# Six of the eight branch blocks of each merge as three pairs of seven half-size products

## The chip, the cores and the metric

The kernel runs on one core of a Trainium2 chip. The metric is the device time of one execution in microseconds, lower is better. Five engines take part: TensorE (matmuls, PE in the profile, PEld its weight loads), VectorE (DVE), ScalarE (ACT), GpSimd (POOL), and SyncE (SP), which issues all transfers between main memory and the on-chip memory. They run side by side and wait for each other by counting semaphores.

## The reference

One layer of an encoder step, in float32, for 512 prompt tokens and 8 x 16 sample tokens (640 in all), model width 1024:

```python
xn = rms_norm(x, p['norm_mix_pre'])
z = xn @ p['w_in']                       # q/k/v, forget, RG-LRU, GLA, and 3 x 1024 merge gates
...
branches = jnp.stack([y_fox, y_lru, y_gla], axis=2)             # three branches, 1024 wide each
proj = jnp.einsum('btnc,ncd->btnd', branches, p['w_branch'])    # a 1024x1024 weight per branch
gates = jax.nn.sigmoid(mg).reshape(B, T, N_BRANCH, D_MODEL)
mix = jnp.sum(gates * proj, axis=2) @ p['w_out']
x = x + rms_norm(mix, p['norm_mix_post'])
hn = rms_norm(x, p['norm_mlp_pre'])
u = jnp.square(jax.nn.relu(hn @ p['w_up'])) @ p['w_down']
x = x + rms_norm(u, p['norm_mlp_post'])
```

The change is in the lines `proj`, `gates` and the sum in `mix`: the merges. The attention heads, the RG-LRU, GLA and the MLP are computed as before.

## The kernel before

Activations lie with the features on the 128 partitions (8 tiles `k`) and the 640 tokens along the free axis, in two halves of 320 (`HT`). Each operand is kept as two parts: `hi`, the value rounded to the matmul's float32 format, and `lo`, the remainder. A product is three matmuls: hi x hi, hi x lo, lo x hi. `XH`/`XL` are the normed input, `YH`/`YL` the current branch's output.

Weights stream in blocks of 128 output features, numbered by `Lin(b)`. For each block SyncE loads 512 KB into `raw[b % 2]`, ScalarE copies it to `WH` (`hi`), VectorE subtracts to get `WL` (`lo`), and TensorE does 48 matmuls of 128x320 (`block`, L654): 24 for token half `h = 0` into the accumulator bank `Z[0]`, then 24 for `h = 1` into `Z[1]`. `z_done[h]` counts finished halves, `z_free[h]` counts halves that have been read; a half of block `b` starts only when the same half of block `b - 1` has been read.

A merge `r` (0 after the attention heads, 1 after the RG-LRU, 2 after GLA) has 16 blocks: eight gate blocks (weights of `w_in`, input `X`) and eight branch blocks (weights of `w_branch[r]`, input `Y`). Two gate blocks come first, then the first branch block (`late_block`, L865, which starts with the tiles of `Y` that are ready early), and from there gate and branch blocks alternate. A gate block is read by ScalarE (`gate`, L1358: tanh), a branch block by VectorE (`add`): one multiplication by the gate (L2009), which frees the bank, and one operation that adds the result into `MIX` (L2013, L2015). The last two blocks are both branch blocks. The first two gate blocks of merge 0 lie in the window of the last attention head: between halves of blocks TensorE does pieces of that head (units `u[0]` to `u[5]`: scores, transposes of the softmax and products with V).

Behind merge 2 comes the output projection: `MIX` is split into `hi` and `lo` (`mix_split_hi`, `mix_lo`), `w_out` comes in eight parts of 512 KB in the order `OUT_SEQ` (n is the half of the output features, kp the quarter of the input features); `out_first` does the four parts of n = 0 (30 matmuls of 128x512 each, L1050), `out_second` the four of n = 1 (L1071). Two parts at a time fit into `raw`; SyncE issues part d when part d - 2 has been subtracted. SyncE's queue also holds five loads for the stage behind (three gain vectors, `x` again): L590 to L592, ahead of the eight parts.

The MLP behind it already uses the seven-product form for three of its four groups (`products`, L1154; the additions are L2315 and L2334, the sums over tokens L2286 to L2299): with the weight of two blocks cut into quarters A11, A12, A21, A22 (input half by output block) and the tokens into halves, seven products of half the input and half the tokens replace eight.

Of the kernel before, what the change touches and what calls it, by code (L numbers as in the profile page):

```python
# [98 lines left out]
def build(nc, ins, outs):  # L99
# [29 lines left out]
    B_FOX = 1  # L129
    B_MG = [0, 0, 0]  # L130
    B_MG[0] = B_FOX + 3 * FOX_HEADS
    B_LRU = B_MG[0] + 2 * KT
    B_MG[1] = B_LRU + 2 * LRU_N
    B_GLA = B_MG[1] + 2 * KT
    B_MG[2] = B_GLA + 6 * GLA_H
    B_OUT = B_MG[2] + 2 * KT
# [3 lines left out]


# [9 lines left out]
    with ExitStack() as ctx:  # L151
# [114 lines left out]
        u_hi = sem("u_hi")  # L266
        rx_in = sems("rx_in0 rx_in1")
# [49 lines left out]
        def quads_r(start):  # L317
# [8 lines left out]
        WHF, WLF = ([w[q // 2][:, 4 * (q % 2):4 * (q % 2) + 4, :] for q in range(4)] for w in (WH, WL))  # L326
        RAWN, WHN, WLN = ([w[s][:, :, :].rearrange("p k n -> p (k n)").rearrange("p (k n) -> p k n", n=512) for s in range(2)]
                          for w in (raw, WH, WL))
# [41 lines left out]
        P_INIT = 4  # L370
# [21 lines left out]
        OUT_SEQ = ((0, 0), (1, 0), (1, 1), (0, 1), (1, 2), (1, 3), (0, 2), (0, 3))  # L392
# [12 lines left out]
        def _(sp):  # L405
# [105 lines left out]
            def merge_begin(r):  # L511

                gate_load(r, Lin(0), Lin(B_MG[r]))
                gate_load(r, Lin(1), Lin(B_MG[r] + 1))
                branch_load(r, Lin(0), Lin(B_MG[r] + 2))

            def merge(r):
                with sp.Fori(0, KT - 2) as i:
                    gate_load(r, Lin(2, (1, i)), Lin(B_MG[r] + 3, (2, i)))
                    branch_load(r, Lin(1, (1, i)), Lin(B_MG[r] + 4, (2, i)))  # L520
                branch_load(r, Lin(KT - 1), Lin(B_MG[r] + 2 * KT - 1))
# [5 lines left out]
            def lru_loads(n, first=False):  # L527
# [4 lines left out]
                if not first:  # L532
                    sp.wait_ge(g_mm, n.v)
# [55 lines left out]
            for g, v in ((G1, n_mix_post), (G2, n_mlp_pre), (G3, n_mlp_post)):  # L589
                sp.dma_start(g[:, :], v[0:1, :].broadcast_to((P, D))).then_inc(x_again, 16)  # L590
            sp.dma_start(X2[:, 0:NTP, :], x_prompt[0].rearrange("(t p) d -> p t d", p=P)).then_inc(x_again, 16)
            sp.dma_start(X2[:, NTP, :], x_sample.rearrange("b t d -> (b t) d")).then_inc(x_again, 16)  # L592
# [18 lines left out]
            def form_loads(g, gl):  # L611

                sp.wait_ge(w_lo, (gl * KT + B_DN).v)
                for p in range(KT // 2):
                    pg = (gl + -1) * 4 + p
                    if p >= 2:
                        sp.wait_ge(f_lo, ((pg + -2) * 7 + (6 + P_INIT)).v)
# [4 lines left out]
                sp.wait_ge(f_lo, (((gl + -1) * 4 + 2) * 7 + (6 + P_INIT)).v)  # L622
# [20 lines left out]
        def _(pe):  # L643
            def block(b, s, AH, AL, after=(None, None), a_ready=None):

                pe.wait_ge(w_lo, (b + 1).v)
                for h in range(2):
                    if b.terms or b.c > 0:
                        pe.wait_ge(z_free[h], b.v)
                    for k in range(KT):  # L650
                        if a_ready is not None:
                            a_ready(h, k)
                        for i, (w, x) in enumerate(((WH, AH), (WH, AL), (WL, AH))):
                            mm = pe.matmul(Z[h][:, 0:HT], w[s][:, k, :], x[:, k, h * HT:(h + 1) * HT],  # L654
# [79 lines left out]
            def fox_window(a, par, proj):  # L734
# [104 lines left out]
                else:  # L839
                    merge_begin(0, (u[0], u[1]), (u[2], u[3]))  # L840
                    u[4]()
                    u[5]()

            def merge_begin(r, after0=(None, None), after1=(None, None)):

                block(Lin(B_MG[r]), B_MG[r] % 2, XH, XL, after0)
                block(Lin(B_MG[r] + 1), (B_MG[r] + 1) % 2, XH, XL, after1)
# [7 lines left out]
            def late_block(b, s, y_sem, early, y_early, y_count):  # L855

                pe.wait_ge(w_lo, (b + 1).v)
                for ks in (range(early), range(early, KT)):
                    pe.wait_ge(y_sem, y_count if ks.stop == KT else y_early)
                    for h in range(2):  # L860
                        if ks.start == 0:
                            pe.wait_ge(z_free[h], b.v)
                        for k in ks:
                            for i, (w, x) in enumerate(((WH, YH), (WH, YL), (WL, YH))):
                                mm = pe.matmul(Z[h][:, 0:HT], w[s][:, k, :], x[:, k, h * HT:(h + 1) * HT],  # L865
# [4 lines left out]
            def merge(r, y_sem, early, y_early, y_count):  # L870

                s = B_MG[r] % 2
# [1592 lines left out]
```

## Time and profile before

| | |
|---|---|
| time, median of 3 runs | 1491.81 us (1489.45 to 1492.04) |
| the profiled execution's own time | 1490.71 us |
| its span, first to last instruction | 1489.0 us |
| TensorE busy | 1463.7 us, 98% of the span, 9530 matmuls |
| VectorE busy | 783.2 us, 53% |
| ScalarE busy | 645.3 us, 43% |
| GpSimd busy | 17.7 us, 1% |
| main memory | 143.13 MB moved, 96 GB/s on average |

The profile is that of one execution. Matmuls overlap, so the start of a matmul to the start of the next is its price, and the busy share of TensorE says only that it hardly waits. In rows of a timeline the first number is the start, the second the duration, and a bracket holds the idle time of the engine ahead of the instruction and what ended it.

### The profile page before, as it was taken

Reading aid. Unit: us, or ns where it says so; the run is one execution under the profiler, and the core shown is the slowest. Engines: PE = TensorE matmul, PEld = TensorE weight load, DVE = VectorE, ACT = ScalarE, POOL = GpSimd, SP = SyncE. Lnnn points to the kernel's source line nnn. Section 1 sums busy time; section 2 is a strip of 40 time slices with the busy share of each in tenths; the row PEclk is TensorE's granted clock in tenths of the full one; section 3 lists DMA queues with packets and bytes.
Section 4 is the critical chain, followed back from the end, with each engine's and each line's share of the span. In section 5 each row is a group of like instructions: output and inputs, shape, how many; then the busy total and the mean of one; then the engine's idle time right before and its main releaser. Section 6 shows DMA issues by size and latency. Waiting matters only on the chain.

```text
span 1489.0 us, 25436 instructions
## 1 busy us (share of the span) xinstructions
PE 1463.7 (98%) x9530; PEld 1354.3 (91%) x9530; DVE 783.2 (53%) x1395; ACT 645.3 (43%) x1196; POOL 17.7 (1%) x30
## 2 busy tenths in 40 slices
PE   8999999999999999999999999999999999999998
PEld 6999999899998989998988989998898998998986
DVE  8455555522368863333554553353637672763855
ACT  7433333322177772234554642133553471551652
POOL 1000000000000000000000000000100000000001
PEclk9999999999999999999999999999999999999999
DMA  7877867322222232232432322253022321423221
GB/s 166 178 152 156 164 135 151 84 71 71 74 64 63 66 86 72 70 100 61 118 99 74 116 74 72 84 203 95 16 84 71 87 76 69 109 70 99 86 85 71
DMA packets 275081, 143.13 MB, mean 96 GB/s; under 512 B 73639, under 2 KB 260712, under 8 KB 275006
## 3 DMA queue, kind: packets, MB, share of 16 engines
q1 hardware_dynamic: 275014, 142.20, 36.4%
q8 instruction: 46, 0.75, 0.2%
q14 instruction: 21, 0.17, 0.0%
HBM read 129.34 MB, written 12.84 MB: 95 GB/s over the span
## 4 chain that ended last, share of the span: by engine, by line
PE 83%; DVE 6%; ACT 5%; issue 4%; DMA 1%; DVEq 0%; ACTq 0%; SPq 0%
PE psum L654 40%; PE psum L1125 12%; PE psum L1154 10%; PE psum L1086 4%; PE psum L1181 2%; PE psum L1071 2%; PE psum L1050 2%; PE psum L865 1%; PE psum L776 1%; PE psum L806 1%; ACT arena L1473 1%; DVE arena L2145 1%; PE psum L787 1%; DVE arena L2090 1%; PE psum L1013 1%
## 5 line engine op out<-in xcount | busy, mean ns | idle before, releaser
L654 PE MATMUL psum<-XH,w_hi 128*128 128x320 f32 x1408 | 444.9, 316 | 3.3 <-ACT arena L1463 1.9
L654 PE MATMUL psum<-XH,w_lo 128*128 128x320 f32 x1408 | 435.1, 309 | 0.0
L654 PE MATMUL psum<-XL,w_hi 128*128 128x320 f32 x1408 | 434.8, 309 | 0.0
L1814 DVE TENSOR_TENSOR w_lo<-w_raw,w_hi 128x1024 fp32r<-128x1024 f32 x129 | 157.7, 1223 | 240.2 <-ACT w_hi L1273 229.5
L654 PEld LDWEIGHTS psum<-XH,w_hi 128*128 128x128 f32 x1408 | 264.4, 188 | 15.9 <-issue 8.4
L654 PEld LDWEIGHTS psum<-XL,w_hi 128*128 128x128 f32 x1408 | 264.6, 188 | 0.6
L654 PEld LDWEIGHTS psum<-XH,w_lo 128*128 128x128 f32 x1408 | 264.3, 188 | 0.0
L1273 ACT CAST w_hi<-w_raw 128x1024 fp32r<-128x1024 f32 x127 | 132.8, 1046 | 158.5 <-PE psum L654 104.0
L1125 PE MATMUL psum<-w_hi,YH 128*128 128x512 f32 x280 | 109.1, 390 | 0.1
L1125 PE MATMUL psum<-w_lo,YH 128*128 128x512 f32 x280 | 109.0, 389 | 0.0
L1125 PE MATMUL psum<-w_hi,YL 128*128 128x512 f32 x280 | 109.0, 389 | 0.0
L654 PE MATMUL psum<-YH,w_hi 128*128 128x320 f32 x336 | 103.9, 309 | 0.6 <-DVE gates L2009 0.6
L654 PE MATMUL psum<-YH,w_lo 128*128 128x320 f32 x336 | 103.8, 309 | 0.0
L654 PE MATMUL psum<-YL,w_hi 128*128 128x320 f32 x336 | 103.8, 309 | 0.0
L1278 ACT ACTIVATE arena<-psum 128x320 f32<-128x320 f32 x96 | 41.6, 434 | 113.0 <-PE psum L654 113.0
L1358 ACT ACTIVATE gates<-psum 128x320 f32<-128x320 f32 x48 | 20.9, 437 | 115.8 <-PE psum L654 115.8
L654 PEld LDWEIGHTS psum<-YH,w_hi 128*128 128x128 f32 x336 | 63.1, 188 | 0.8 <-issue 0.8
L2009 DVE SCALAR_TENSOR_TENSOR gates<-gates,psum 128x320 f32<-128x320 f32 x48 | 23.4, 487 | 76.6 <-PE psum L654 65.3
L1154 PE MATMUL psum<-arena_r,w_hi 128*128 128x320 f32 x288 | 63.5, 308 | 0.0
L654 PEld LDWEIGHTS psum<-YL,w_hi 128*128 128x128 f32 x336 | 63.1, 188 | 0.0
L654 PEld LDWEIGHTS psum<-YH,w_lo 128*128 128x128 f32 x336 | 63.1, 188 | 0.0
L1125 PEld LDWEIGHTS psum<-w_hi,YH 128*128 128x128 f32 x280 | 52.6, 188 | 11.3 <-DVE w_lo L2344 0.5
(336 smaller groups left out, 2495.3 us busy)
## 6 DMA issues: line engine op xcount, KB each, us to landing
w_raw<-in_w_in_dram SPq DMA_DIRECT2D x88, 512.0 KB, 3.7
w_raw<-in_w_down_dram SPq DMA_DIRECT2D x32, 512.0 KB, 3.5
w_raw<-in_w_branch_dram SPq DMA_DIRECT2D x24, 512.0 KB, 3.9
w_raw<-in_w_up_dram SPq DMA_DIRECT2D x20, 512.0 KB, 4.2
arena<-in_cache_fox_k_dram SPq DMA_DIRECT2D x32, 256.0 KB
arena<-in_cache_fox_v_dram SPq DMA_DIRECT2D x8, 1024.0 KB
out_dram<-arena SPq DMA_DIRECT2D x26, 256.0 KB, 2.5
arena<-in_w_up_dram SPq DMA_DIRECT2D x12, 512.0 KB, 6.1
```

Of the source, the lines that this page charges most:

```text
L654: mm = pe.matmul(Z[h][:, 0:HT], w[s][:, k, :], x[:, k, h * HT:(h + 1) * HT], start=(k == 0 and i == 0), stop=(k == KT - 1 and i == 2))
L1050: mm = pe.matmul(DBK[t], y[:, 2 * kp + k, tok(t)], w[s][:, k, :], start=(kp == 0 and k == 0 and i == 0), stop=(kp == KP - 1 and k == 1 and ...
L1071: mm = pe.matmul(OUTB[t], y[:, 2 * kp + k, tok(t)], w[kp][:, k, :], start=(kp == 0 and k == 0 and i == 0), stop=(kp == KP - 1 and k == 1 a ...
L1086: mm = pe.matmul(bk[:, 0:HT], w[s][:, k, :], x[:, k, h * HT:(h + 1) * HT], start=(k == 0 and i == 0), stop=(k == KT - 1 and i == 2))
L1125: mm = pe.matmul(DBK[t], y[:, 2 * kp + k, tok(t)], w[s][:, k, :], start=(kp == 0 and k == 0 and i == 0), stop=(kp == KP - 1 and k == 1 and ...
L1154: mm = pe.matmul(bank[bk][:, 0:HT], w[q][:, k, :], x[:, k, :], start=(i < A12 and k == 0 and j == 0), stop=(k == 3 and j == 2), skip_group ...
L1181: mm = pe.matmul(DBK[t], y[:, 2 * kp + k, tok(t)], w[kp][:, k, :], start=(kp == 0 and k == 0 and i == 0), stop=(kp == KP - 1 and k == 1 an ...
L1273: act.copy(WH[s][:, :, :], raw[s][:, :, :]).then_inc(w_hi, 1)
L1278: act.activation(dst, Z[h][:, 0:HT], ACT.Copy, scale=scale).then_inc(z_free[h], 1)
L1358: act.activation(GT[:, s, h * HT:(h + 1) * HT], Z[h][:, 0:HT], ACT.Tanh, scale=0.5).then_inc(z_free[h], 1)
L1814: dve.tensor_tensor(WL[s][:, :, :], raw[s][:, :, :], WH[s][:, :, :].bitcast(F32), ALU.subtract).then_inc(w_lo, 1)
L2009: dve.scalar_tensor_tensor(out=g, in0=g, scalar=1.0, in1=Z[h][:, 0:HT], op0=ALU.add, op1=ALU.mult).then_inc(z_free[h], 1)
```

## The change

Of a merge's sixteen blocks ten stay: eight gate blocks and two branch blocks (0 and 1). Branch blocks 2 to 7 become three pairs; each pair is seven products of 12 matmuls. The order on TensorE is now: gates 0, 1, 2, branch 0 (`late_block`), gate 3, branch 1, gates 4 and 5, pair 1, gate 6, pair 2, gate 7, pair 3. In merge 0 the third gate block lies in the last head's window, with `u[4]` behind its first half and `u[5]` behind its second. The sums over tokens that the products need (three sums with `hi` and `lo`, and a fourth that overwrites a quarter of `Y`) are built once per merge, in two rounds, between the early blocks. Four more gates are kept in the arena until their pair is done. The factor 0.5 of the gate goes into the split of `MIX`. The w_out parts are loaded in another order, and the five loads for the next stage stand behind the fifth part.

```diff
@@ TensorE
-                late_block(Lin(B_MG[r] + 2), s, y_sem, early, y_early, y_count)
-                block(Lin(B_MG[r] + 3), 1 - s, XH, XL)
-                block(Lin(B_MG[r] + 4), s, YH, YL)
-                block(Lin(B_MG[r] + 5), 1 - s, XH, XL)
-                with pe.Fori(1, KT // 2 - 1) as i:
-                    for q in range(2):
-                        b = Lin(B_MG[r] + 2 + 2 * q, (4, i))
-                        block(b, s, YH, YL)
-                        block(b + 1, 1 - s, XH, XL)
-                for q in range(2):
-                    block(Lin(B_MG[r] + 2 * KT - 2 + q), (s + q) % 2, YH, YL)
+                late_block(Lin(B_MG[r] + 3), (B_MG[r] + 3) % 2, y_sem, early, y_early, y_count)
+                turn(4, XH, XL)
+                turn(5, YH, YL)
+                turn(6, XH, XL)
+                turn(7, XH, XL)
+                pair_products(r, 1)
+                turn(8, XH, XL)
+                pair_products(r, 2)
+                turn(9, XH, XL)
+                pair_products(r, 3)
...
+                for i, bk, xh, xl in ((A11, a, YH[:, lo_k, h0], YL[:, lo_k, h0]), (S2, b, T2H, T2L), (S3, c, T3H, T3L),
+                                      (S1, d, T1H, T1L), (A12, a, YH[:, hi_k, h0], YL[:, hi_k, h0]),
+                                      (A22, c, YH[:, lo_k, h1], YL[:, lo_k, h1]), (S4, d, YH[:, hi_k, h1], YL[:, hi_k, h1])):
+                    pe.wait_ge(f_lo, pg * 7 + i + 1)
...
+                    if i >= A12:
+                        pe.wait_ge(c_read, pg * 5 + i - A12 + 1)
+                    wh, wl = m_hi_lo(r, p, i)
+                    for k in range(4):
+                        for j, (w, x) in enumerate(((wh, xh), (wh, xl), (wl, xh))):
...
@@ ScalarE
+                turn_hi(4)
+                turn_hi(5)
+                m_token_hi(r, 0)
+                gates(3)
+                turn_hi(6)
+                turn_hi(7)
+                m_token_hi4(r, 0)
+                gate(r, 4, Lin(B_MG[r] + 6), 0)
+                m_token_hi(r, 1)
+                gate(r, 4, Lin(B_MG[r] + 6), 1)
+                for p in range(1, 4):
+                    j = KT - 4 + p
+                    m_form_hi(r, p, A11)
+                    m_form_hi(r, p, S2)
+                    if p == 1:
+                        m_token_hi4(r, 1)
+                    gates(j)
+                    m_form_hi(r, p, S3)
+                    m_form_hi(r, p, S1)
+                    m_form_hi(r, p, A12)
+                    m_first_out(r, p)
+                    m_form_hi(r, p, A22)
+                    m_form_hi(r, p, S4)
+                    turn_hi(KT - 1 + p)
@@ VectorE
+                turn_lo(4)
+                m_add(r, 0, 0)
+                m_token_parts(r, 0)
+                m_add(r, 0, 1)
+                turn_lo(5)
+                m_token_sums(r, 0)
+                m_token_lo(r, 0)
+                turn_lo(6)
+                m_token_parts(r, 1)
+                m_add(r, 1, 0)
+                m_add(r, 1, 1)
+                m_token_sums(r, 1)
+                turn_lo(7)
+                m_token_lo(r, 1)
...
+                    m_form_lo(r, p, S4)
+                    m_combine(r, p, 2)
+                    turn_lo(KT - 1 + p)
+                    m_chunk(r, p, "c22")
+                    m_chunk(r, p, "c11")
+                    if (r, p) == (2, 3):
+                        mix_lo(0)
+                        mix_lo(1)
+                    m_combine(r, p, 3)
+                    m_chunk(r, p, "c21")
+                    m_combine(r, p, 4)
+                    m_chunk(r, p, "c12")
@@ SyncE
-        OUT_SEQ = ((0, 0), (1, 0), (1, 1), (0, 1), (1, 2), (1, 3), (0, 2), (0, 3))
+        OUT_SEQ = ((0, 0), (0, 1), (1, 0), (0, 2), (1, 1), (0, 3), (1, 2), (1, 3))
...
             for d, (n, kp) in enumerate(OUT_SEQ):
                 sp.wait_ge(w_lo, B_OUT + d - 1)
                 sp.dma_start(RAWN[(B_OUT + d) % 2], w_out_v[:, 2 * kp:2 * kp + 2, n * 512:(n + 1) * 512]).then_inc(raw_in[(B_OUT + d) % 2], 16)
+                if d == 4:
+                    sp.wait_ge(p_done, M_PAIRS * 7)
+                    x_loads()
```

`m_token_parts` adds `hi` and `lo` back together for four quarters of `Y` (four additions of 128x640), `m_token_sums` makes the four sums from them (four more, each from the one ahead), `m_token_hi` is three copies on ScalarE behind the semaphore `mt_sum` that the last of these raises, `m_token_lo` three subtractions. `m_add` is what `add` was, for one half. `m_form` builds S1 to S4 of a pair's weight, `m_form_hi` and `m_form_lo` split the seven weights, `m_combine` sums products, `m_chunk` multiplies a quarter by its gate and adds it into `MIX`.

How the order of instructions moves on the engines is shown at three places. The first is VectorE in the first merge, from the subtraction of gate block 3's weights on; before, two blocks of the loop over the merge:

```order
L1814 TENSOR_TENSOR w_lo0<-w_raw0,w_hi0 128x1024 [waits w_hi]
...
L2009 SCALAR_TENSOR_TENSOR gates<-gates,psum 128x320 [waits z_done0]
...
L2013 TENSOR_SCALAR arena<-gates 128x320
...
L2009 SCALAR_TENSOR_TENSOR gates<-gates,psum 128x320 [waits z_done1,dve_step]
...
L2013 TENSOR_SCALAR arena<-gates 128x320
...
L1814 TENSOR_TENSOR w_lo1<-w_raw1,w_hi1 128x1024 [waits w_hi]
```

and now:

```order
L1989 TENSOR_TENSOR w_lo1<-w_raw1,w_hi1 128x1024 [waits w_hi]
L2178 SCALAR_TENSOR_TENSOR gates<-gates,psum 128x320 [waits z_done0]
L2182 COPY arena<-gates 128x320 [waits z_free0]
L2196 TENSOR_TENSOR arena<-YH,YL 128x640 [waits dve_step]
L2196 TENSOR_TENSOR arena<-YH,YL 128x640 x3
L2178 SCALAR_TENSOR_TENSOR gates<-gates,psum 128x320 [waits z_done1,dve_step]
L2182 COPY arena<-gates 128x320 [waits z_free1]
L1989 TENSOR_TENSOR w_lo0<-w_raw0,w_hi0 128x1024 [waits w_hi]
L2202 TENSOR_TENSOR arena<-arena 128x640
L2203 TENSOR_TENSOR arena<-arena 128x640 [waits dve_step]
L2204 TENSOR_TENSOR arena<-arena 128x640 [waits dve_step]
L2205 TENSOR_TENSOR arena<-arena 128x640 [waits dve_step]
```

The multiplication of the second half (L2178 behind `z_done1`) now has four additions of 128x640 ahead of it, and the sums follow the next weight subtraction.

The second place is ScalarE in the same stretch: weight copies, and the tanh of a gate block's two halves. Before, in the loop:

```order
L1273 CAST w_hi1<-w_raw1 128x1024 [waits z_done1]
...
L1358 ACTIVATE gates<-psum 128x320 [waits mix_sum]
L1358 ACTIVATE gates<-psum 128x320 [waits mix_sum,z_done1]
...
L1273 CAST w_hi0<-w_raw0 128x1024 [waits z_done1,raw_in0]
...
L1273 CAST w_hi1<-w_raw1 128x1024 [waits z_done1]
```

and now, from the weight copy of gate block 3 on:

```order
L1382 CAST w_hi1<-w_raw1 128x1024 [waits z_done1,raw_in1]
L1382 CAST w_hi0<-w_raw0 128x1024 [waits z_done1,raw_in0]
L1567 CAST arena_r<-arena 128x640 [waits kv_stored,mt_sum]
L1567 CAST arena_r<-arena 128x640 x2
L1467 ACTIVATE arena<-psum 128x320 [waits z_done0]
L1467 ACTIVATE arena<-psum 128x320 [waits z_done1]
L1382 CAST w_hi1<-w_raw1 128x1024 [waits z_done1,raw_in1]
```

The tanh of gate 3 (L1467) stands behind the three copies of token sums (L1567), which wait for VectorE.

The third place is SyncE's queue at the end of merge 2. Before:

```order
L410 DMA w_raw0<-in_w_branch_dram 128x8x128 [waits w_lo]
L590 DMA arena<-in_norm_mix_post_dram 128x1024 [waits gs_stored,gy_done]
L590 DMA arena<-in_norm_mlp_pre_dram 128x1024
L590 DMA arena<-in_norm_mlp_post_dram 128x1024
L591 DMA arena<-in_x_prompt_dram 128x4x1024
L592 DMA arena<-in_x_sample_dram 128x1024
L595 DMA w_raw1<-in_w_out_dram 128x2x512 [waits w_lo]
```

and now:

```order
L577 DMA arena<-in_w_branch_dram 128x8x128 [waits f_lo]
L577 DMA arena<-in_w_branch_dram 128x8x128
L668 DMA w_raw1<-in_w_out_dram 128x2x512 [waits w_lo,gs_stored,gy_done]
...
L668 DMA w_raw1<-in_w_out_dram 128x2x512 [waits w_lo]
L662 DMA arena<-in_norm_mix_post_dram 128x1024 [waits p_done]
L662 DMA arena<-in_norm_mlp_pre_dram 128x1024
L662 DMA arena<-in_norm_mlp_post_dram 128x1024
L663 DMA arena<-in_x_prompt_dram 128x4x1024
L664 DMA arena<-in_x_sample_dram 128x1024
L668 DMA w_raw0<-in_w_out_dram 128x2x512 [waits w_lo]
```

The five loads have moved from ahead of the first w_out part to between the fifth and the sixth.

## Rows read from the trace of the kernel before

**Rows 1.** The page's busy times: busy us, share of the span, instructions.
```profile
PE 1463.7 (98%) x9530; PEld 1354.3 (91%) x9530; DVE 783.2 (53%) x1395; ACT 645.3 (43%) x1196; POOL 17.7 (1%) x30
```

**Rows 2.** Timeline of TensorE in merge 0: start, duration, line, operation.
```profile
313.37 0.31 PE L654 MATMUL psum<-YH,w_hi 128*128 128x320 f32 x1
...
397.85 0.31 PE L654 MATMUL psum<-XH,w_hi 128*128 128x320 f32 x1
```

**Rows 3.** Page, groups: busy us, mean ns, idle time ahead; the MLP's products.
```profile
L1154 PE MATMUL psum<-arena_r,w_hi 128*128 128x320 f32 x288 | 63.5, 308 | 0.0
```

**Rows 4.** Timeline of TensorE in the last two attention heads.
```profile
258.78 0.39 PE L654 MATMUL psum<-XH,w_hi 128*128 128x320 f32 x1
...
270.95 0.39 PE L654 MATMUL psum<-XH,w_hi 128*128 128x320 f32 x1
...
290.58 0.59 PE L776 MATMUL psum<-arena 128*128 128x512 f32 x1
...
298.75 0.39 PE L865 MATMUL psum<-YH,w_hi 128*128 128x320 f32 x1
```

**Rows 5.** Timeline of VectorE and TensorE behind merge 0's late block.
```profile
305.63 0.49 DVE L2009 SCALAR_TENSOR_TENSOR gates<-gates,psum 128x320 f32<-128x320 f32 x1 [4.05 <-PE psum L865]
306.27 0.33 DVE L2013 TENSOR_SCALAR arena<-gates 128x320 f32 x1 [0.16 <-DVE gates L2009]
...
306.26 0.38 PE L654 MATMUL psum<-XH,w_hi 128*128 128x320 f32 x1 [0.23 <-DVE gates L2009]
```

**Rows 6.** Timeline of VectorE and ScalarE: sums over tokens in the MLP.
```profile
1120.02 2.29 DVE L2286 TENSOR_TENSOR arena<-XH,XL 128x640 f32<-128x640 f32 x3
...
1123.08 0.82 DVE L2288 TENSOR_TENSOR arena<-arena 128x640 f32<-128x640 f32 x1
1123.94 0.82 DVE L2289 TENSOR_TENSOR arena<-arena 128x640 f32<-128x640 f32 x1
...
1126.40 1.22 DVE L1814 TENSOR_TENSOR w_lo<-w_raw,w_hi 128x1024 fp32r<-128x1024 f32 x1
...
1126.52 1.98 ACT L1690 CAST arena_r<-arena 128x640 fp32r<-128x640 f32 x3 [2.21 <-DVE gates L2291]
```

**Rows 7.** Start of merge 1: timelines; a window with busy times, granted clock, DMA.
```profile
549.77 0.77 ACT L1358 ACTIVATE gates<-psum 128x320 f32<-128x320 f32 x2
...
550.36 0.39 PE L865 MATMUL psum<-YH,w_hi 128*128 128x320 f32 x1 [2.63 <-ACT gates L1358]
...
551.00:554.00 3.00, 3.00 (x13) 3.00 (x12) 2.21 (x7) 1.67 (x2) 0.00 (x0) 0.50 0.00 0
...
559.40 0.39 PE L654 MATMUL psum<-XH,w_hi 128*128 128x320 f32 x1 [0.23 <-DVE gates L2009]
```

**Rows 8.** Weight operations: whole blocks (page groups), half blocks in the MLP.
```profile
L1814 DVE TENSOR_TENSOR w_lo<-w_raw,w_hi 128x1024 fp32r<-128x1024 f32 x129 | 157.7, 1223 | 240.2 <-ACT w_hi L1273 229.5
L1273 ACT CAST w_hi<-w_raw 128x1024 fp32r<-128x1024 f32 x127 | 132.8, 1046 | 158.5 <-PE psum L654 104.0
...
L2321 DVE TENSOR_TENSOR w_lo<-gates,w_hi x36: 683/687/693, 1168.4 to 1422.6; 128x512 fp32r<-128x512 f32 x36
L1704 ACT CAST w_hi<-gates x36: 614/618/624, 1167.3 to 1421.2; 128x512 fp32r<-128x512 f32 x36
```

**Rows 9.** SyncE's timeline; then landing times of w_out parts, the first, all eight.
```profile
971.97 0.38 SPq L410 DMA_DIRECT2D w_raw<-in_w_branch_dram  x1
...
978.72 0.38 SPq L595 DMA_DIRECT2D w_raw<-in_w_out_dram  x1
...
w_raw<-in_w_out_dram SPq DMA_DIRECT2D x1, 512.0 KB, 10.3
...
w_raw<-in_w_out_dram SPq DMA_DIRECT2D x8, 512.0 KB, 3.9
```

**Rows 10.** Timeline of TensorE: last branch block, output projection.
```profile
990.98 0.38 PE L654 MATMUL psum<-YH,w_hi 128*128 128x320 f32 x1 [0.58 <-DVE gates L2009]
...
998.09 0.39 PE L1050 MATMUL psum<-w_hi,XH 128*128 128x512 f32 x1
...
1025.32 0.39 PE L1071 MATMUL psum<-arena_r,XH 128*128 128x512 f32 x1
```

More of the change, by code:

```diff
@@ L139, in build, with wsl @@
     N_BLK = B_DN + NG * KT
+    def wsl(b):
+        c = b.c if isinstance(b, Lin) else b
+        return (c + sum(c >= B_MG[r] + KT + q for r in range(3) for q in range(3))) % 2
     R_CONV0, R_H0, R_CW, R_CB, R_BA, R_BX, R_LAM, R_BG, R_GN = 0, 24, 32, 36, 37, 38, 39, 40, 41
@@ L531, in lru_loads @@
                 load(b + 1, 1 - B_LRU % 2, w_in_v[:, :, c(clg)])
-                if not first:
+                if first:
+                    sp.wait_ge(p_done, 3 * 7)
+                else:
                     sp.wait_ge(g_mm, n.v)
@@ L839, in fox_window, with merge_begin @@
                 else:
[L840 to L847, printed above, removed]
+                    merge_begin(0, (u[0], u[1]), (u[2], u[3]), (u[4], u[5]))
+            def merge_begin(r, *after):
+                for q in range(3):
+                    block(Lin(B_MG[r] + q), (B_MG[r] + q) % 2, XH, XL, after[q] if q < len(after) else (None, None))
             fox_window(Lin(0), 0, True)
@@ L1367, in take @@
                     if not proj:
-                        if part < 2:
-                            gate(0, Lin(part), b + part, part, h)
+                        gate(0, part, b + part, h)
                     else:
@@ new lines, in m_token_hi4, with gates, turn_hi @@
+            def m_token_hi4(r, q):
+                act.wait_ge(mt_sum, 2 * r + q + 1)
+                act.wait_ge(z_done[1], B_MG[r] + 6)
+                act.copy(quad(YH, q, 0, 1), MTT[r][3 + q]).then_inc(mt_hi4, 1)
+            def merge(r):
+                def gates(j):
+                    for h in range(2):
+                        gate(r, j, Lin(B_MG[r] + G_AT[j]), h)
+                def turn_hi(k):
+                    hi(Lin(B_MG[r] + k), (B_MG[r] + k) % 2)
+                if r > 0:
+                    turn_hi(3)
+                    gates(2)
+                turn_hi(4)
[12 more added lines that the diff above has]
+                    m_form_hi(r, p, S2)
+                    if p == 1:
+                        m_token_hi4(r, 1)
[7 more added lines that the diff above has]
+                    turn_hi(KT - 1 + p)
@@ L1464, in lru_window @@
                 else:
-                    gate(1, Lin(0), b, 0, 0)
+                    gate(1, 0, b, 0)
                 if lag:
@@ new lines, in m_add @@
+            def m_add(r, j, h):
+                b = B_MG[r] + (3, 5)[j]
+                g, m = gate_at(r, j, h), one(MIX[:, j, h * HT:(h + 1) * HT])
+                dve.wait_ge(z_done[h], b + 1)
+                dve.scalar_tensor_tensor(out=g, in0=g, scalar=1.0, in1=Z[h][:, 0:HT],
+                                         op0=ALU.add, op1=ALU.mult).then_inc(z_free[h], 1)
+                dve.wait_ge(z_free[h], b + 1)
+                if r == 0:
+                    ins_ = dve.tensor_copy(m, g)
+                else:
+                    ins_ = dve.tensor_tensor(m, m, g, ALU.add)
+                if h == 0:
+                    step(ins_)
+                else:
+                    ins_.then_inc(mix_sum, 1)
```

397 lines of the change are left out of this document (272 added, 125 removed).

## The prediction

> **What bounds the kernel now.** I read the page's busy times first, then TensorE's waits, then its timeline. TensorE is busy for 98% of the span [rows 1], so the question is what each of its stretches is made of. In a merge its matmuls start at an even pace: from 313.37 to 397.85 lie twelve blocks of 48 matmuls [rows 2], 84.48 us / 576 = 0.1467 us for each start (the 0.31 us shown for one overlaps the next). A block is 7.04 us, half a block 3.52 us. Inside the merges VectorE and ScalarE are idle most of the time and nothing but the matmul count sets the pace. So the change gains by what it takes off TensorE, and loses by each wait that it puts in front of it. The profiled execution took 1490.71 us, with 1.71 us of it outside its span of 1489.0; it is 1.1 us under the median of the runs, and the sum is made against it.
>
> **What is removed.** (a) Per merge, six branch blocks (288 matmuls) become three pairs of 84 (252). Three merges: 108 x 0.1467 = **-15.84 us**. That a product starts at the same pace is seen in the MLP, whose same form of products shows 0.308 us for one and no idle time [rows 3].
> (b) The third gate block goes behind the last head. Before, the units of that head behind the second gate block ran without matmuls between them: 290.58 to 298.75, 8.17 us. In the head ahead of it the same two units lay in a block: 258.78 to 270.95 less 7.04 = 5.13 us [rows 4]. **-3.04 us**.
> (c) In the third merge the last branch block waited 0.58 us for the accumulator [rows 10]; that block is gone: **-0.58 us**.
>
> **What is added, first place: the head of each merge.** The sums over tokens (24 VectorE instructions of 128x640 per merge) lie between things that TensorE waits for. I follow merge 0 with the times that its late block has before. VectorE multiplies the first half at 305.63 (0.49) and TensorE goes on at 306.26 [rows 5], as before. Now the copy of 0.33 follows (to 306.60), and then four additions of 128x640: 0.82 each, three of them together 2.29, so neighbours overlap by 0.085 [rows 6]; they end at 309.66. Only behind them stands the multiply that frees the second half: 309.70 to 310.19, and with the 0.14 that TensorE took after the first one, 310.33. TensorE wanted that half at 306.26 + 3.52 = 309.78: a wait of 0.55.
> The gate block then ends at 310.33 + 3.52 = 313.85, and the branch block behind it needs its accumulator freed by ScalarE's tanh. But ScalarE has three copies of token sums ahead of that tanh. VectorE first does a copy, a weight subtraction of 1.22 [rows 6] and four dependent additions, whose starts lie 0.86 apart [rows 6]: 310.60 + 1.13 = 311.73, and 3 x 0.86 + 0.82 later it is 315.13. ScalarE's three copies take 1.98 [rows 6], of which the last 0.1 overlaps the tanh: 315.16 + 1.88 = 317.04, the tanh is 0.44 long, and TensorE starts 0.15 after a tanh (549.77 + 0.44 to 550.36 [rows 7]): 317.63. **Wait: 317.63 - 313.85 = 3.78 us.** Queued behind it on TensorE is everything else; VectorE and ScalarE are themselves what it waits for, so nothing covers it.
> In merges 1 and 2 the copy becomes an addition of 0.49, and the two waits become about 0.72 and 3.91. Together 0.55 + 2 x 0.72 = **+1.99** and 3.78 + 2 x 3.91 = **+11.60**.
> The rest of the head holds: VectorE's second round of sums ends about 6 us before the first pair (its multiplies wait for the branch block, not the reverse), and the third-gate block in merges 1 and 2 takes over the old late block's wait (2.63 in merge 1 [rows 7]) unchanged.
>
> **The clock.** After the one idle stretch of 2.63 us TensorE's granted clock fell to 0.50, the lower of its two levels (1.2 instead of 2.4 GHz), from 551 to 554, and the 48 matmuls that began at 550.36 took until 559.40 - 0.23 = 559.17, 8.81 instead of 7.04 us [rows 7]. So a gap of this size costs 1.77 more. I charge that to each new gap longer than 2.63; bounds are 0 and 1.77. The Trainium skill, "TensorE: Matmul & The Clock Gate", section "What's actually happening", says that the number of matmuls at half clock differs from run to run of one kernel (6, 11 or 14) and warns against fitting one count. By that page the four prices would differ among themselves, and at half of that row on average the sum would be 3.5 us lower; no run here shows the spread.
>
> **Pairs.** In 19.36 us (12.32 of products, 7.04 of gate block) VectorE has 11 operations of 128x512 (0.69), five sums and up to eight gate operations of 128x320 (0.49) and one weight subtraction (1.22) [rows 8]: 15.2 us. In order: forms S3 and S1 can be converted only when the gate block ends; 0.2 + 0.44 (tanh) + 0.62 + 0.69 [rows 8] = 2.0 us after the pair starts, wanted at 3.52. Behind the last product come a sum, two gate operations, two forms and the subtraction for A11: about 4.6 us, wanted after 7.04. So 0 there; upper bound 0.7 per pair if each hand-over were 0.1 later than seen.
>
> **What is added, second place: the start of the output projection.** Before, 14 us of branch blocks covered the conversion of the sum over branches; now only pair 3 does. Counted from its start: VectorE's last weight subtraction ends at 9.55, two chunks with two operations each at 11.5, two conversions of 128x640 at 13.0; the first output matmul waits from 12.32 to 13.15: **+0.83**.
> Then the loads. The five late loads (three gain vectors, x) now stand behind the fifth of the eight w_out parts in SyncE's queue, and the other three behind them. A w_out part issued into that queue landed after 10.3 us, against 3.9 in the middle case [rows 9]: data come in the order of issue. From the issue of the load ahead of the x loads (971.97) to the landing of the part behind them (978.72 + 10.3) it was 17.05 us [rows 9]. Now the fifth part goes out when the third is subtracted, at 20.0 by the chain above (13.0, then a sum, a chunk, a sum, a chunk to 16.2, then 1.22, two of 0.82, 1.22), so the sixth lands at 37.05, is converted (1.05) and subtracted (1.22) [rows 8] and TensorE can use it at 39.5. One part is (1025.32 - 998.09) / 4 = 6.81 us of matmuls [rows 10]; TensorE wants that fourth part of the first half at 13.15 + 3 x 6.81 = 33.6. **+6.0**, and a gap of the kind that drops the clock.
> Everything behind is as before: the seventh and eighth part land while that unit runs.
>
> **Sum.** -15.84 - 3.04 - 0.58 = -19.46. Added: 1.99 + 11.60 + 0.83 + 6.0 = 20.42, and 4 x 1.77 = 7.08. Net **+8.0**: 1490.7 + 8.0 = **1498.7 us**.
>
> **Rivals.** (1) The waits come, but the clock holds or dips shorter at the gaps of 3.8 to 3.9. With no price at any gap: +1.0, 1491.7; against it speaks that 2.63 was enough. 0.10.
> (2) The sixth w_out part is not held up. Then +8.0 - 6.0 - 1.77 = +0.2, 1490.9. The Trainium skill, "DMA: Bandwidth & Descriptors", section "Queues, rings and completion order", says that completion is not first in, first out per issuing engine, which would allow it; the 10.3 us [rows 9] are against it, since a part that overtook would have shown 3.9. 0.07.
> (3) Faster: the wait in front of the branch block does not come, because the token sums and their copies are done when the gate block ends. That decides at one point: ScalarE's third copy must end by 313.4 in merge 0's times instead of 317.0. It would take off 11.60 and three clock prices: 8.0 - 11.60 - 5.31 = -8.9, 1481.8. For it speaks only that the VectorE rows were taken in another stage; against it that they vary by 0.01 there. 0.12.
> (4) Pairs also starve (VectorE at 15.2 of 19.36 us): nine times 0.7 more, 1505. 0.07.
> My own case: 0.64.
>
> **Range and chances.** A measurement of this kernel tells about 0.2% (3 us) from no change. Faster is (3) and a remainder: 0.12. Same is (1), (2): 0.17. Slower 0.71. The range leaves out most of (3) and the end of (4): 1488 to 1504; the likeliest case alone runs from 1493.5 (half the clock price, output wait 4.5) to 1502.
>
> **What would show it.** TensorE: about 0.6 us idle in the gate block behind each late block, released by the multiply, then about 3.8 in front of the branch block, released by a tanh, then half clock for 3 us or more; no idle time in pair products; about 6 us in the fourth output part, released by a weight subtraction whose own wait is ScalarE's for the w_out load. It is wrong if that tanh runs before the copies end, if the sixth part lands within 5 us of its issue, or if products start slower than 0.147 us apart.

## The result, and the profile after

The changed kernel takes 1497.63 us (median of 5 runs, 1497.14 to 1499.15), the kernel before 1491.81 (1489.16 to 1492.37, 5 runs): ratio 1.0045, 95% interval 1.0033 to 1.0056, so slower: by 5.8 us between the medians, by 6.7 by the ratio. The profiled execution took 1497.41 us with a span of 1495.7; the span of before was 1489.0, so the two traces stand 6.7 us apart. Forecast were 1498.7 and, against the profiled execution of before, +8.0.

The page's busy times answer to [rows 1]: 108 matmuls fewer, VectorE and ScalarE 111 and 36 us busier.

```profile
PE 1457.5 (97%) x9422; PEld 1344.7 (90%) x9422; DVE 894.2 (60%) x1579; ACT 681.4 (46%) x1274; POOL 17.8 (1%) x30
```

TensorE's waits in the changed kernel (line that waited, line waited for: us in total, times, longest):

```profile
PE psum L730 <- ACT arena L1467: 10.7, 3, 3.6
PE psum L1155 <- DVE w_lo L2171: 5.5, 1, 5.5
PE psum L730 <- ACT gates L1467: 3.2, 2, 2.6
...
PE psum L1191 <- DVE XL L1995: 1.6, 1, 1.6
...
PE psum L730 <- DVE gates L2178: 1.0, 4, 0.3
PE psum L1155 <- DVE XL L2165: 0.6, 1, 0.6
```

The first two rows are new: three waits for the tanh of gate block 3 (L1467), one for the weights of the fourth output part (L2171). The third is the old wait of merge 1 [rows 7] and the fourth one from the MLP, which both kernels have. The last row, at the start of the output projection, is new too.

The head of merge 0, from the timelines of VectorE, ScalarE and TensorE in turn (they answer to [rows 5, 6]):

```profile
309.64 0.49 DVE L2178 SCALAR_TENSOR_TENSOR gates<-gates,psum 128x320 f32<-128x320 f32 x1 [4.12 <-PE psum L939]
...
310.52 3.03 DVE L2196 TENSOR_TENSOR arena<-YH,YL 128x640 f32<-128x640 f32 x4
313.59 0.49 DVE L2178 SCALAR_TENSOR_TENSOR gates<-gates,psum 128x320 f32<-128x320 f32 x1
...
318.06 0.83 DVE L2205 TENSOR_TENSOR arena<-arena 128x640 f32<-128x640 f32 x1
...
318.92 1.98 ACT L1567 CAST arena_r<-arena 128x640 fp32r<-128x640 f32 x3 [7.73 <-DVE arena L2205]
320.80 0.76 ACT L1467 ACTIVATE arena<-psum 128x320 f32<-128x320 f32 x2
...
310.27 0.39 PE L730 MATMUL psum<-XH,w_hi 128*128 128x320 f32 x1 [0.23 <-DVE gates L2178]
...
321.37 0.60 PE L730 MATMUL psum<-YH,w_hi 128*128 128x320 f32 x1 [3.46 <-ACT arena L1467]
...
329.83 0.31 PE L730 MATMUL psum<-XH,w_hi 128*128 128x320 f32 x1
```

The four additions stand ahead of the multiply of 313.59; the sums end at 318.89; ScalarE, idle for 7.73 us with the tanh behind it in its queue, makes the three copies first. From gate block 3 to branch block 1 it is 321.37 - 310.27 = 11.10 us; its matmuls and the old hand-over take 7.11 of that, the wait in front of the branch block 3.46, so 0.53 is left for the multiply (in merges 1 and 2, in the same way, 0.70 and 0.71; the list of waits has only the idle part of it, in its row for L2178). Then the branch block takes 329.83 - 321.37 = 8.46 and not 7.04, since the clock is down. Windows of TensorE (stretch, length, busy time, then behind the count of matmuls the granted clock, the transfer engines' busy share and GB/s): two stretches behind merge 0's wait, one behind merge 1's old wait of 2.63, two behind merge 2's wait:

```profile
321.40:323.00 1.60, 1.60 (x6) 0.50 0.00 0
323.00:325.00 2.00, 2.00 (x12) 0.66 0.05 7
549.00:551.00 2.00, 2.00 (x16) 1.00 0.75 187
...
920.00:922.00 2.00, 2.00 (x8) 0.50 0.00 0
922.00:924.00 2.00, 2.00 (x9) 0.50 0.25 40
```

At the output projection, SyncE's queue, ScalarE's conversion of the sixth w_out part, and TensorE:

```profile
1003.78 0.55 SPq L663 DMA_DIRECT2D arena<-in_x_prompt_dram  x1
1004.38 0.67 SPq L664 DMA_DIRECT2D arena<-in_x_sample_dram  x1
1005.36 0.38 SPq L668 DMA_DIRECT2D w_raw<-in_w_out_dram  x1
...
1019.07 1.04 ACT L1800 CAST w_hi<-w_raw 128x1024 fp32r<-128x1024 f32 x1 [10.69 <-DMA w_raw<-in_w_out_dram]
...
995.25 0.47 PE L1155 MATMUL psum<-w_hi,XH 128*128 128x512 f32 x1 [0.59 <-DVE XL L2165]
...
1021.43 0.79 PE L1155 MATMUL psum<-w_hi,XH 128*128 128x512 f32 x1 [5.50 <-DVE w_lo L2171]
...
1031.20 0.39 PE L1176 MATMUL psum<-arena_r,XH 128*128 128x512 f32 x1
```

The sixth part, issued at 1005.36 behind the five loads, is there 13.7 us later.

### The profile page after: what moved, and what is told of

It reads as the page before. It is cut to its first block and busy times, and to the rows that moved or that the text cites. A ratio compares the mean times of both kernels' runs of the same rounds, so it can differ in the third digit from the quotient of the medians.

```text
span 1495.7 us, 25317 instructions
## 1 busy us (share of the span) xinstructions
PE 1457.5 (97%) x9422; PEld 1344.7 (90%) x9422; DVE 894.2 (60%) x1579; ACT 681.4 (46%) x1274; POOL 17.8 (1%) x30
## 5 line engine op out<-in xcount | busy, mean ns | idle before, releaser
L730 PE MATMUL psum<-XH,w_hi 128*128 128x320 f32 x1408 | 445.5, 316 | 6.2 <-ACT gates L1467 3.2
L730 PE MATMUL psum<-XH,w_lo 128*128 128x320 f32 x1408 | 435.0, 309 | 0.0
L730 PE MATMUL psum<-XL,w_hi 128*128 128x320 f32 x1408 | 434.9, 309 | 0.0
L1382 ACT CAST w_hi<-w_raw 128x1024 fp32r<-128x1024 f32 x109 | 114.0, 1046 | 105.9 <-PE psum L730 23.9
L2548 DVE TENSOR_TENSOR YL<-arena,YH 128x320 fp32r<-128x320 f32 (+1 forms) x64 | 31.5, 492 | 59.2 <-ACT YH L1849 31.1
L1230 PEld LDWEIGHTS psum<-w_hi,YL 128*128 128x128 f32 x280 | 52.5, 188 | 11.0
L1230 PEld LDWEIGHTS psum<-w_lo,YH 128*128 128x128 f32 x280 | 52.6, 188 | 10.6
L1259 PE MATMUL psum<-XL,w_hi 128*128 128x320 f32 x192 | 59.3, 309 | 0.0
L1259 PE MATMUL psum<-XH,w_hi 128*128 128x320 f32 x192 | 59.3, 309 | 0.0
L1259 PE MATMUL psum<-XH,w_lo 128*128 128x320 f32 x192 | 59.3, 309 | 0.0
L1547 ACT CAST w_hi<-arena 128x512 fp32r<-128x512 f32 x54 | 32.5, 619 | 53.7 <-DVE arena L2234 28.5
```

The source lines that it names most:

```text
L730: mm = pe.matmul(Z[h][:, 0:HT], w[wsl(b)][:, k, :], x[:, k, h * HT:(h + 1) * HT], start=(k == 0 and i == 0), stop=(k == KT - 1 and i == 2))
L1230: mm = pe.matmul(DBK[t], y[:, 2 * kp + k, tok(t)], w[s][:, k, :], start=(kp == 0 and k == 0 and i == 0), stop=(kp == KP - 1 and k == 1 and ...
L1259: mm = pe.matmul(bank[bk][:, 0:HT], w[q][:, k, :], x[:, k, :], start=(i < A12 and k == 0 and j == 0), stop=(k == 3 and j == 2), skip_group ...
L1382: act.copy(WH[wsl(b)][:, :, :], raw[s][:, :, :]).then_inc(w_hi, 1)
L1547: act.copy(m_hi_lo(r, p, i)[0], m_src(r, i)).then_inc(f_hi, 1)
L2548: dve.tensor_tensor(YL[:, j, half], UQ[:, half].unsqueeze(1), YH[:, j, half].bitcast(F32), ALU.subtract).then_inc(u_done[h], 1)
```

## The experiments

They were run in three sets, each on one chip with the kernel before beside it, which took 1490.3 to 1490.7 us in the median. Every comparison below is with the changed kernel's 1497.63 (or its trace) unless another is named. That time is from a set of its own, in which the kernel before took 1491.81, so a comparison across sets holds to about 1 us. "Half clock" is granted clock 0.50, which is 1.2 of 2.4 GHz.

**The tanh ahead of the copies** (ScalarE, each merge)

```diff
-                m_token_hi(r, 0)
                 gates(3)
+                m_token_hi(r, 0)
```

> In each merge ScalarE's tanh of gate block 3 is put ahead of the three copies of token sums; nothing else changes. Theory (the copies hold the tanh back, and the gap lets the clock fall): the waits of 3.5 to 3.6 us in front of branch block 1 and the half-clock stretches behind them go, 16.1 us in all; but TensorE then wants VectorE's multiply of branch block 1 some 2.0 us before VectorE, which has four additions of 128x640 ahead of it, comes to it, so a new wait of about 2.0 stands in front of gate block 4 in each merge, too short to cost clock: about 1487.5 us. Rival 1 (no new wait): 1481.5. Rival 2 (the wait was not ScalarE's order, or VectorE's sums bind TensorE just behind): 1494 to 1498.

Measured: 1489.92 us (1486.24 to 1492.63, 12 runs; ratio to before 0.9994, 0.9986 to 1.0003). The three waits of 3.5 to 3.6 are gone, and the new ones stand where the theory had them, 1.77, 1.93 and 2.00 us in front of gate block 4. VectorE and TensorE in merge 0, then TensorE and a window of it behind the longest of the new waits, in merge 2:

```profile
323.45 3.03 DVE L2196 TENSOR_TENSOR arena<-YH,YL 128x640 f32<-128x640 f32 x4
326.51 0.49 DVE L2178 SCALAR_TENSOR_TENSOR gates<-gates,psum 128x320 f32<-128x320 f32 x1
...
327.14 0.38 PE L730 MATMUL psum<-XH,w_hi 128*128 128x320 f32 x1 [1.77 <-DVE gates L2178]
...
921.20 0.39 PE L730 MATMUL psum<-XH,w_hi 128*128 128x320 f32 x1 [2.00 <-DVE gates L2178]
...
922.00:924.00 2.00, 2.00 (x9) 0.50 0.00 0
```

The time is 2.4 us above the theory's. The profiled execution (1490.34) shows two places for it: behind the gap of 2.00 the clock did fall, which the theory had excluded (gate blocks 4 and 5 of merge 2 took 15.69 instead of 14.08 us), and it fell behind merge 1's old gap too (1.7 us), where it had held in the changed kernel's trace. So the wait was ScalarE's order, and undoing it alone already takes away the loss against before.

**The multiply ahead of the additions** (VectorE, each merge)

```diff
                 m_add(r, 0, 0)
-                m_token_parts(r, 0)
                 m_add(r, 0, 1)
+                m_token_parts(r, 0)
```

> In each merge VectorE's multiply of the second half of branch block 0 is put ahead of the four additions of token parts; nothing else. Theory (two waits in series, and the later one is set by the token sums, which end at the same time): the wait of 0.5 to 0.7 us in gate block 3 goes and the one in front of branch block 1 grows by as much, from 3.5 to about 4.1: no change, 1497.6. Rival (each wait is worth its own length): 1.9 us faster, 1495.7.

Measured: 1498.02 us (1497.12 to 1499.33; ratio 1.0051, 1.0038 to 1.0064); span 1495.4 against 1495.7. The wait in gate block 3 is gone, and TensorE's waits show the other one grown:

```profile
PE psum L730 <- ACT arena L1467: 12.1, 3, 4.2
```

From gate block 3 to branch block 1 of merge 0 it is 11.10 us, as before the edit (322.06 - 310.96). Of two waits in series the earlier one costs nothing as long as the later has a fixed end: the 1.99 us that the prediction counted for it are given back in front of the branch block.

**The five loads behind the sixth w_out part** (SyncE)

```diff
-                if d == 4:
+                if d == 5:
                     sp.wait_ge(p_done, M_PAIRS * 7)
                     x_loads()
```

> The five loads for the next stage stand behind the sixth w_out part in SyncE's queue and not behind the fifth. Theory (data come in the order of the queue): the 5.5 us wait of the fourth output part and its half clock go, 8.7 us; but then the weights of the MLP's first blocks come behind the x loads, ScalarE converts them ahead of the squares of the output, and the second half of the projection waits about 7 us for these: about 1496. Rival (the later loads have time enough): 1488.9.

Measured: 1498.07 us (1497.85 to 1499.39; ratio 1.0051, 1.0038 to 1.0064). The wait in the fourth part is gone, and a longer one stands in the second half of the projection (first fence: TensorE's waits; second: ScalarE's timeline, with what came late):

```profile
PE psum L1176 <- DVE arena L2536: 6.7, 1, 6.7
```

```profile
1030.95 1.05 ACT L1800 CAST w_hi<-w_raw 128x1024 fp32r<-128x1024 f32 x1 [4.29 <-DMA w_raw<-in_w_up_dram]
1032.70 1.05 ACT L1800 CAST w_hi<-w_raw 128x1024 fp32r<-128x1024 f32 x1 [0.70 <-DMA w_raw<-in_w_up_dram]
```

Behind these two stand the squares that TensorE's free bank depends on. The wait moved, as the theory said. The time is 2 us above the theory's 1496, which had no clock behind the new wait: the granted clock was 0.50 there from 1042.2 to 1046.0, 1.9 us.

**The five loads in a queue of their own** (GpSimd issues them; they wait for pair 3 and for the second w_out part's subtraction, which put the first issue at 1000.15, near its old place at 1002.32)

```diff
-                    x_loads()                      # SyncE, behind the fifth part
+            pool.wait_ge(p_done, M_PAIRS * 7)      # GpSimd
+            pool.wait_ge(w_lo, B_OUT + 2)
+            x_loads()
```

> The five loads for the next stage are issued by GpSimd as soon as the last product of pair 3 is done, so in a queue of their own; SyncE's queue holds only weights. Theory (the sixth part was held up by its place in the queue): it lands some 4 to 6 us after its issue, the 5.5 us wait and its half clock go: 1488.9. Rival (the 16 transfer engines are what is short, whatever the queue): parts four to six land 5 to 10 us later than now, and a wait of 2 to 6 us stays: 1492 to 1498.

Measured: 1496.62 us (1493.11 to 1498.01; ratio 1.0037, 1.0024 to 1.0049), the rival's time. SyncE's issue of the sixth part, ScalarE's conversions of the fifth and the sixth, and TensorE's wait:

```profile
1005.90 0.37 SPq L661 DMA_DIRECT2D w_raw<-in_w_out_dram  x1
...
1013.12 1.05 ACT L1803 CAST arena_r<-w_raw 128x1024 fp32r<-128x1024 f32 x1 [8.51 <-DMA w_raw<-in_w_out_dram]
...
1017.22 1.04 ACT L1803 CAST w_hi<-w_raw 128x1024 fp32r<-128x1024 f32 x1 [1.78 <-DMA w_raw<-in_w_out_dram]
...
1019.58 0.77 PE L1145 MATMUL psum<-w_hi,XH 128*128 128x512 f32 x1 [3.42 <-DVE w_lo L2174]
```

The fifth part now comes 7 us later than before the edit (1006.06), the sixth still 11.3 us after its issue, though only the fifth part stands ahead of it in its queue. The 16 transfer engines are full (busy share 1.04 and 1.02, 416 and 401 GB/s from 1008 to 1016). The Trainium skill, "DMA: Bandwidth & Descriptors", section "Issuing engines are not separate DMA queues", says that transfers started by different engines run on the same transfer engines and interleave; these rows agree.

**Another order of the merges' heads** (both edits above on ScalarE and VectorE, and these)

```diff
@@ VectorE
+                m_add(r, 1, 0)
                 m_token_parts(r, 1)
-                m_add(r, 1, 0)
                 m_add(r, 1, 1)
-                m_token_sums(r, 1)
                 turn_lo(7)
+                m_token_sums(r, 1)
@@ ScalarE
-                m_token_hi(r, 1)
                 gate(r, 4, Lin(B_MG[r] + 6), 1)
+                m_token_hi(r, 1)
```

> The head of each merge in another order: ScalarE's tanh of gate block 3 ahead of the copies of token sums and both tanh of gate block 4 ahead of the second round of copies; VectorE's multiply of branch block 0's second half ahead of the token parts, that of branch block 1's first half ahead of the second round, and the weight subtraction of gate block 5 ahead of the second sums. Theory (the head loses its time to what stands ahead of the freeing operations, not to the amount of VectorE's work): no wait over 0.3 us in the three heads but the old one of 2.6 in merge 1; 10.7 + 1.9 us of waits and 5.4 of half clock go: 1497.6 - 18.0 = 1479.6. Rival (VectorE's chain of sums is too long for the blocks that lie beside it, whatever the order): the first pair or gate block 5 waits 1 to 3 us per merge, 1483 to 1489.

Measured: 1480.27 us (1478.38 to 1483.61; ratio to before 0.9932, 0.9919 to 0.9945), 0.7 us from the theory. In TensorE's waits no row for the tanh of gate block 3 is left, merge 1's old wait is as before, and the multiplies' is halved:

```profile
PE psum L730 <- ACT gates L1467: 3.2, 2, 2.6
...
PE psum L730 <- DVE gates L2178: 0.5, 2, 0.2
```

VectorE has the same instructions as in the changed kernel. What cost time was which of them stood ahead of a freeing one.

**Matmuls in the gap** (TensorE, nobody reads the result)

```diff
                 turn(4, XH, XL)
+                for _ in range(20):
+                    pe.matmul(bank[MBK[0]][:, 0:HT], XH[:, 0, 0:P], XH[:, 0, 0:HT], start=True, stop=True)
                 turn(5, YH, YL)
```

> Twenty matmuls of 128x320 that nobody reads are put on TensorE between gate block 3 and branch block 1 of each merge, 2.9 us of the wait of 3.5 to 3.6 us; the order is unchanged, so the end of the wait is too. Theory (idle time, not the wait as such, lets the clock fall): no half clock behind these three gaps, 1497.6 - 5.4 = 1492.2. Rival (the clock falls for another reason, or the filler delays the release): 1496 to 1500.

Measured: 1494.31 us (1491.68 to 1495.20, 11 runs; ratio 1.0019, 1.0011 to 1.0028). The branch block starts as late as ever and runs at full clock (timeline, then a window with the granted clock):

```profile
318.30 3.10 PE L952 MATMUL psum<-XH 128*128 128x320 f32 x20
321.93 0.38 PE L730 MATMUL psum<-YH,w_hi 128*128 128x320 f32 x1 [0.53 <-ACT arena L1469]
```

```profile
322.00:325.00 3.00, 3.00 (x21) 1.00 0.00 0
```

None of the three filled gaps is followed by half clock. In the six traces in which these gaps stand unfilled, half clock follows 16 of 18, so it is TensorE's idle time that lets the clock fall and not the order of the work. The gain is 3.3 and not 5.4: in this trace merge 1's old gap cost 1.71 again, as it did before but not in the changed kernel's trace. The output start comes 3.0 us earlier, of which the sixth part's wait, now 7.49, takes back 2.0.

**The order of the output** (the loads behind the sixth part, and the two weight conversions of the MLP behind the first output row tile)

```diff
@@ ScalarE (VectorE alike, with lo)
-            for n in range(2):
-                act.wait_ge(z_done[1], B_OUT + 2 + n + 1)
-                unit_hi(B_MLP + n, WHN[(B_MLP + n) % 2])
...
                     root(X2[:, t, :], NJ[:, :], t, x2_root)
+                if t == 0:
+                    for n in range(2):
+                        unit_hi(B_MLP + n, WHN[(B_MLP + n) % 2])
```

> The five loads behind the sixth w_out part, and the conversions of the MLP's first two weight blocks behind the first output row tile on ScalarE and VectorE. Theory (the run with the loads alone behind the sixth part moved the wait to ScalarE's queue, where two conversions that wait for weights stood ahead of the squares): both waits go, 1497.6 - 8.7 = 1488.9. Rival (the x loads are late themselves, or bandwidth): a wait of 3 to 7 us stays in the output projection, 1493 to 1498.

Measured: 1494.21 us (1491.14 to 1495.85, 11 runs; ratio 1.0022, 1.0013 to 1.0030). Of the 8.7 us that were expected 3.4 came. Both waits are gone, but a new one of 2.92 stands at 1042.32, for the first normed row tile (128 tokens of the MLP's input):

```profile
1042.32 0.33 PE L746 MATMUL psum<-ident,arena 128*128 128x128 f32 x1 [2.92 <-DVE arena L2006]
```

I had put VectorE's two subtractions ahead of it. The granted clock behind it was 0.50 from 1042.7 to 1046.0, which cost 1.7 more. The time lies in the rival's range, but the wait that stays is not the rival's: it is one of VectorE's order.

**Both orders together** (no other edit)

> The new order of the heads and that of the output together. Theory (the two places are independent and add): 1497.6 - 18.0 - 8.7 = 1470.9, which beats the kernel before by 1.3%, and TensorE's waits from merge 0 to the MLP are those of before but for 0.8 at the start of the output projection. Rival (one place takes back what the other gives): 1476 to 1482.

Measured: 1476.67 us (1475.53 to 1477.89; ratio to before 0.9907, 0.9892 to 0.9921). The heads and the output add: 1480.27 - 3.42 = 1476.85. The theory's 1470.9 is missed by about what the output alone had fallen short by: the 2.9 us wait is here too. So the time lies in the rival's range although neither place takes back what the other gives.

**Both, with the two subtractions spread** (VectorE's part; ScalarE's two copies go behind its second and third row tile)

```diff
-                if t == 0:
-                    for n in range(2):
-                        lo(Lin(B_MLP + n), (B_MLP + n) % 2)
+                if 2 <= t <= 3:                    # behind the normed row tile t - 1
+                    lo(Lin(B_MLP + t - 2), (B_MLP + t - 2) % 2)
```

> The run with both new orders, but the conversions of the MLP's first two weight blocks no longer both stand ahead of VectorE's first normed row tile: one stands behind the first such tile, one behind the second, and on ScalarE behind the second and third root. Theory (in the run before it the two subtractions, 2.4 us, ahead of that tile made the wait of 2.9 us): the wait falls to 0.5 to 1.5 us spread over two places and the kernel gains 2 to 3 us: 1474. Rival (VectorE is the bound of that stage whatever the order, so the 2.9 us only come out later): 1476 to 1477.

Measured: 1475.23 us (1474.52 to 1476.16; ratio to before 0.9893, 0.9878 to 0.9907). The wait of 2.92 is gone. One of 0.95 stands at the third row tile, and one of 1.26 at the MLP's first block, where it was 0.13:

```profile
1034.49 0.33 PE L746 MATMUL psum<-ident,arena 128*128 128x128 f32 x1 [0.95 <-DVE arena L2005]
...
1039.65 0.38 PE L1191 MATMUL psum<-XH,w_hi 128*128 128x320 f32 x1 [1.26 <-issue]
```

From the second half of the projection to the MLP's first block it is 33.21 us instead of 34.12, so 0.9 of the 2.9 is gained. The medians differ by 1.4, between theory and rival, but the two versions were timed in different sets and the intervals of their ratios overlap: which of the two is faster is not shown. Both are about 1% under the kernel before.

**The last head's units bare** (merge 0's third gate block behind both, as before the change)

```diff
-                    merge_begin(0, (u[0], u[1]), (u[2], u[3]), (u[4], u[5]))
+                    merge_begin(0, (u[0], u[1]), (u[2], unit((u[3], None), (u[4], None), (u[5], None))))
```

with ScalarE's two tanh of that block behind the head's last copies.

> The changed kernel, but in the last head the last two units run one behind the other, ahead of the third gate block and not behind its halves, as in the kernel before. Theory (a block between the units hides 3.04 us of waiting for VectorE and ScalarE): those 3.04 come back, but branch block 0 no longer waits 0.47 for the last tiles of Y, which are then ready a block earlier: 1497.6 + 2.6 = 1500.2. Rival (the units wait for nothing that a block hides): 1497 to 1498.

Measured: 1502.72 us (1498.59 to 1505.49, 6 runs; ratio to before 1.0079, 1.0063 to 1.0095). TensorE between the units:

```profile
293.95 0.55 PE L863 MATMUL psum<-ident,arena 128*128 128x128 f32 x3 [1.60 <-DVE arena L2119]
...
298.00 1.06 PE L863 MATMUL psum<-ident,arena 128*128 128x128 f32 x4 [2.27 <-DVE arena L2119]
...
301.72 0.39 PE L730 MATMUL psum<-XH,w_hi 128*128 128x320 f32 x1
308.84 0.31 PE L939 MATMUL psum<-YH,w_hi 128*128 128x320 f32 x1
```

From the last block half ahead of the units (286.19) to the late block it is 22.65 us against 17.08 in the changed kernel (302.76 - 285.68): 5.57. Two parts of it the theory did not have. The second wait is 0.92 longer than in the kernel before, whose row is

```profile
296.40 0.44 PE L787 MATMUL psum<-ident,arena 128*128 128x128 f32 x2 [1.35 <-DVE arena L1939]
```

and the granted clock behind it was 0.50 from 298.2 to 301.5 (1.71 us lost), where it held in the kernel before. What is left, 2.94, is close to the 3.04 at which the cover was priced. Why the second wait is longer was not traced. The 0.47 was no wait for Y: the late block took 7.44 us although Y was complete.

## Why the prediction was right, step by step

The two traces, place by place (us, after less before):

| step of the prediction | forecast | measured |
|---|---|---|
| pairs instead of blocks | -15.84 | -15.84 (a pair 12.31; starts 0.1467 apart) |
| third gate block in the last head | -3.04 | -3.20 |
| wait of the last branch block | -0.58 | gone |
| multiply of gate block 3's second half | +1.99 | +1.94 |
| tanh behind the copies | +11.60 | +10.71 (3.46, 3.62, 3.63) |
| half clock in the merges | +5.31 | +5.41 (1.42, 1.60, 2.39) |
| start of the output projection | +0.83 | +0.76 |
| fourth output part, wait and clock | +6.0, +1.77 | +5.65, +3.07 |
| clock at merge 1's old gap | 0 | -1.54 |
| second half of the projection | 0 | +1.01 |

The pair row comes from two rows of TensorE's timeline, the first product of pair 1 and the first matmul behind the pair:

```profile
343.92 0.31 PE L984 MATMUL psum<-YH,w_hi 128*128 128x320 f32 x1
...
356.23 0.31 PE L730 MATMUL psum<-XH,w_hi 128*128 128x320 f32 x1
```

The fourth output part is 1031.20 - 995.25 = 35.95 us for the first half of the projection, against 27.23 [rows 10], split by the gap's length. What is left, up to 0.5 us at each of six places from the last head to the MLP, sums to about -0.7.

**The mechanism held.** The waits stood where they were put, behind the instructions that were named, and each was within 0.4 us of its size. The run with the tanh ahead shows that the copies hold it back; the head in another order shows that the loss in the three heads (10.71 + 1.94 + 5.41 = 18.1 us by the trace, 17.4 by the times) is one of order. TensorE's waits have no row for the pair products, against rival 4. Rival 3, that the copies are done in time, was 3 us off its point: the third copy ends at 320.90, gate block 3 at 310.27 + 7.11 + 0.53 = 317.91.

**What was off.** (1) The clock was charged 1.77 at each new gap, from one row. The traces have 0, 1.4 to 1.9 or 2.4 to 3.1 behind gaps of 2.6 us and more; the four came to 8.48 instead of 7.08, and the sum came out right because the one missing at merge 1's old gap (-1.54) takes that back. That term was right by luck of the draw as much as by the row. (2) The two head waits were worked out in series, the later one from the end of the earlier one, so their sum is right. But they stand in the sum as two prices, and the end of the later one hangs on the token sums alone: removing the earlier one gained nothing. The 1.99 were not a cost of their own. (3) The sixth part was said to be held up by its place in the queue. In a queue of its own it was nearly as late; at least most of the delay is the bytes of the five loads on transfer engines that are full. The time was right since both readings give it. The remedy differs: moving the loads to another queue does little, moving them behind the part works, if what then waits for them is moved as well. (4) The second half of the projection was taken as unchanged and lost 1.0: 0.35 of it is a wait for VectorE at 1042.92 and 0.13 one ahead of the MLP's first block, the rest was not traced.

## What to carry to other kernels

When work is added to engines that idle, count what stands ahead of each instruction that frees a buffer, not how busy the engine is: the same VectorE and ScalarE instructions cost 17 us in one order and next to nothing in another. Remove the latest of several waits in a row first, and look at what the freed stage meets next; twice here a wait that was removed came back one stage later. A product that saves matmuls saved them here at the old pace wherever its operands were there, so the gain came as forecast and the order is where it was lost.

## What was not expected of the hardware

The same gap does not do the same to TensorE's clock. Merge 1's old gap, 2.62 to 2.64 us in all twelve profiles, was followed by half clock in eight (1.6 to 1.7 us lost, as time x (1 - clock)) and by none in four: the changed kernel, the run with the multiply ahead, the new head and the new output. Gaps of 3.4 to 4.2 us cost 1.5 to 2.9 us and twice nothing (merge 2, in the runs with the own queue and with the bare units); one of 2.00 cost 1.71 where 1.77 and 1.93 cost nothing, and the MLP's gap of 1.56, in every trace, cost 1.71 in one of them. The Trainium skill, "TensorE: Matmul & The Clock Gate", section "What's actually happening", says that the count of slow matmuls at the start of one kernel varies from run to run. These rows agree for gaps inside a kernel, and add that it can be zero. It fits that the runs with the tanh ahead, with gaps near 2 us, scatter widely (1486.24 to 1492.63). How much of that scatter is the clock was not shown: the fastest of the twelve had the highest mean granted clock, 0.997, but the five with 0.994 still range from 1489.53 to 1492.63.
